# A two-layer streaming encoder: latent-attention heads handled in pairs, softmax totals spread by TensorE, and another order of copies and exponentials on ScalarE

### What is the reference?

```python
SEQ, MLA_HEADS, MLA_NOPE, MLA_ROPE, MLA_V = 512, 8, 64, 32, 64   # CHUNK = 64, Q_BLOCK = 128

def block_causal_attention(q, k, v):        # q, k: 64 + 32 columns a head, v: 64
    ...
    def one_block(args):
        q_blk, qc = args
        s = jnp.einsum('bqhd,bkhd->bhqk', q_blk, k) * scale
        mask = k_chunk[None, :] <= qc[:, None]
        s = jnp.where(mask, s, jnp.finfo(jnp.float32).min)
        p = jax.nn.softmax(s, axis=-1).astype(v.dtype)
        return jnp.einsum('bhqk,bkhe->bqhe', p, v)

def hybrid_mixer(...):
    qh = (rms_norm(mq, mla_q_norm_g) @ mla_w_q_up).reshape(B, S, MLA_HEADS, MLA_NOPE + MLA_ROPE)
    q_pe = apply_rope(qh[..., MLA_NOPE:], cos, sin)
    kvh = (rms_norm(mkv, mla_kv_norm_g) @ mla_w_kv_up).reshape(B, S, MLA_HEADS, MLA_NOPE + MLA_V)
    k_pe = apply_rope(mkr[:, :, None, :], cos, sin)      # one for all heads
    q_mla = jnp.concatenate([qh[..., :MLA_NOPE], q_pe], axis=-1)
    k_mla = jnp.concatenate([kvh[..., :MLA_NOPE], k_pe for every head], axis=-1)
    o_mla = block_causal_attention(q_mla, k_mla, kvh[..., MLA_NOPE:]).reshape(B, S, MLA_WIDTH)
    ...                                                  # o_gla and o_ret: linear attention
    return jnp.concatenate([o_mla, o_gla, o_ret], axis=-1) @ w_out
```

### Which lines change?

The heads are numbered in pairs: step m belongs to head `m // 8 * 2 + m % 2` and block `m % 8 // 2`. The keys of two heads come from one product. The values become the stationary operand and the turned probabilities the moving one, with the two heads on two halves of the output partitions, so that the outputs come out turned; the products of a pair of steps stand together in every second step. TensorE spreads the inverse totals over the partitions, ScalarE copies them, and VectorE multiplies the outputs of two heads by them. The low part of the heads is made on GpSimd. On ScalarE each step's copy of turned probabilities is followed by the exponential of step n+2 in place of n+3. Odd heads have their rotated rows first; q and k have four buffers each, the turned probabilities three. The weights are laid out to match, before the launch.

```diff
+EXP_AHEAD = 2
...
+def head_and_block(m):
+    return m // 8 * 2 + m % 2, m % 8 // 2
+
+def nope_rows(h):
+    return slice(h % 2 * NOPE, (h % 2 + 1) * NOPE)
+
+def rope_rows(h):
+    return slice((1 - h % 2) * NOPE, (2 - h % 2) * NOPE)
...
-        pair_out = (kt_gla, kt_ret)
+        q_of = (qT[:, 0, :], qT[:, 1, :], acc[:], q_spare[:])
+        k_of = (kT[:, 0, :], kT[:, 1, :], sin[:], zg[:])
+        head_share, head_out = (t[:].rearrange("p b f -> p (b f)") for t in (kt_gla, kt_ret))
+        p_of = (probT[:, 0, :], probT[:, 1, :], ks_ret[:])
...
-                    def make_k(h):
-                        pe.wait_ge(q_kept, due(q_kept, h + 1))
-                        pe.wait_ge(q_ready, due(q_ready, h + 1))
-                        at = h * (NOPE + DV)
-                        mm(ps[0:NOPE, QK_BANK, :], wkv[:, at:at + NOPE], ckv[:], start=True, stop=True).then_inc(k_psum, 1)
+                    def make_k(i):
+                        pe.wait_ge(q_kept, due(q_kept, 2 * i + 1))
+                        pe.wait_ge(q_ready, due(q_ready, 2 * i + 1))
+                        mm(ps[:, QK_BANK, :], wkv[:, 2 * i * NOPE:(2 * i + 2) * NOPE],
+                           ckv[:], start=True, stop=True).then_inc(k_psum, 1)
...
-                    def values(m):
-                        h, b = divmod(m, BLK)
-                        pe.wait_ge(turn_kept, due(turn_kept, m + 1))
+                    def values(p):
+                        h, b = head_and_block(2 * p)
+                        pe.wait_ge(turn_kept, due(turn_kept, 2 * p + 2))
                         if b == 0 and h:
 
-                            pe.wait_ge(head_kept, due(head_kept, h))
+                            pe.wait_ge(heads_scaled, due(heads_scaled, h // 2))
                         for kk in range(b + 1):
-                            last = mm(ps[:, OUT_BANK, b * DV:(b + 1) * DV], probT[:, m % 2, kk * P:(kk + 1) * P],
-                                      v_mla[:, kk, h * DV:(h + 1) * DV], start=kk == 0, stop=kk == b)
+                            for e in range(2):
+                                last = mm(ps[e * DV:(e + 1) * DV, OUT_BANK, b * P:(b + 1) * P],
+                                          v_mla[:, kk, (h + e) * DV:(h + e + 1) * DV],
+                                          p_of[(2 * p + e) % 3][:, kk * P:(kk + 1) * P], start=kk == 0, stop=kk == b)
                         last.then_inc(valued, 1)
+                    def spread_shares(i):
+                        pe.wait_ge(share_ready, due(share_ready, i + 1))
+                        if i < HEADS // 2 - 1:
+                            pe.wait_ge(q_kept, due(q_kept, 2 * i + 4))
+                            pe.wait_ge(q_ready, due(q_ready, 2 * i + 4))
+                        for b in range(BLK):
+                            for e in range(2):
+                                at = 2 * b + e
+                                last = mm(ps[e * DV:(e + 1) * DV, QK_BANK, b * P:(b + 1) * P],
+                                          share[:].rearrange("p a b -> p (a b)")[:, at:at + 1].broadcast_to([P, DV]),
+                                          ident[:], start=True, stop=True)
+                        last.then_inc(share_spread, 1)
...
-                    def turn_heads(i, bank):
-                        pe.wait_ge(head_kept, due(head_kept, 2 * i + 2))
-                        if bank == QK_BANK:
-                            pe.wait_ge(k_kept, due(k_kept, min(2 * i + 5, HEADS)))
-                        for b in range(BLK):
-                            last = nc.tensor.transpose(ps[:, bank, b * P:(b + 1) * P], pair_out[i % 2][:, b, :], ident[:])
-                        last.then_inc(heads_turned, 1)
...
                     make_q(1)
                     scores(0)
-                    make_k(1)
                     scores(1)
                     scores(2)
                     for n in range(STEPS):
-                        h, b = divmod(n, BLK)
+                        i = n // 8 + 1
                         turn(n)
-                        if n:
-                            values(n - 1)
-                        if h + 2 < HEADS and b == 1:
-                            make_q(h + 2)
-                        if h + 2 < HEADS and b == 2:
-                            make_k(h + 2)
-                        if h and h % 2 == 0 and b == 3:
-                            turn_heads(h // 2 - 1, QK_BANK)
+                        if n and n % 2 == 0:
+                            values(n // 2 - 1)
+                        if i < HEADS // 2:
+                            if n % 8 == 0:
+                                make_q(2 * i)
+                            elif n % 8 == 2:
+                                make_k(i)
+                            elif n % 8 == 4:
+                                make_q(2 * i + 1)
+                        if n % 8 == 7:
+                            spread_shares(i - 1)
                         linear(n)
                         if n + AHEAD < STEPS:
                             scores(n + AHEAD)
...
                     def exps(m):
-                        width = (m % BLK + 1) * P
+                        width = (head_and_block(m)[1] + 1) * P
                         act.wait_ge(top_ready, due(top_ready, m + 1))
+                        if m >= 16 and m % 8 == 0:
+                            act.wait_ge(share_ready, due(share_ready, m // 8 - 1))
                         if m >= 3:
 
                             act.wait_ge(turned, due(turned, m - 2))
                         af(prob[:, m % 3, 0:width], ps[:, RING[m % 4], 0:width], ACT.Exp, scale=QK ** -0.5,
                            bias=minus_top[:, m % 4:m % 4 + 1],
-                           accum_out=total[:, m // BLK % 2, m % BLK:m % BLK + 1]).then_inc(exped, 1)
+                           accum_out=total[:, m // 8 % 2, m % 8:m % 8 + 1]).then_inc(exped, 1)
 
                     def keep_turn(m):
-                        width = (m % BLK + 1) * P
+                        width = (head_and_block(m)[1] + 1) * P
                         act.wait_ge(turned, due(turned, m + 1))
-                        if m >= 2:
-                            act.wait_ge(valued, due(valued, m - 1))
-                        af(probT[:, m % 2, 0:width], ps[:, RING[m % 4], 0:width], ACT.Copy).then_inc(turn_kept, 1)
-                    def keep_heads(i, bank):
-                        act.wait_ge(heads_turned, due(heads_turned, i + 1))
-                        af(xH[:, i, :], ps[:, bank, :], ACT.Copy).then_inc(headsH_ready, 1)
+                        if m >= 3:
+                            act.wait_ge(valued, due(valued, (m - 3) // 2 + 1))
+                        af(p_of[m % 3][:, 0:width], ps[:, RING[m % 4], 0:width], ACT.Copy).then_inc(turn_kept, 1)
+                    def keep_heads(i):
+                        act.wait_ge(heads_scaled, due(heads_scaled, i + 1))
+                        af(xH[:, i, :], head_out, ACT.Copy).then_inc(headsH_ready, 1)
+                    def keep_shares(i):
+                        act.wait_ge(share_spread, due(share_spread, i + 1))
+                        if i:
+                            act.wait_ge(heads_scaled, due(heads_scaled, i))
+                        else:
+                            act.wait_ge(ds_ready, due(ds_ready, BLK))
+                        af(head_share, ps[:, QK_BANK, :], ACT.Copy).then_inc(share_kept, 1)
...
                     keep_k(0)
                     keep_q(1)
                     exps(0)
-                    keep_k(1)
                     exps(1)
-                    exps(2)
                     act.wait_ge(cleared, due(cleared, 1))
                     for n in range(STEPS):
-                        h, b = divmod(n, BLK)
+                        i = n // 8 + 1
                         keep_turn(n)
-                        if h and h % 2 == 0 and b == 3:
-                            keep_heads(h // 2 - 1, QK_BANK)
-                        if h + 2 < HEADS and b == 1:
-                            keep_q(h + 2)
-                        if h + 2 < HEADS and b == 2:
-                            keep_k(h + 2)
+                        if n + EXP_AHEAD < STEPS:
+                            exps(n + EXP_AHEAD)
+                        if n > 8 and n % 8 == 1:
+                            keep_heads(i - 2)
+                        if n % 8 == 7:
+                            keep_shares(i - 1)
+                        if i < HEADS // 2:
+                            if n % 8 == 0:
+                                keep_q(2 * i)
+                            elif n % 8 == 2:
+                                keep_k(i)
+                            elif n % 8 == 4:
+                                keep_q(2 * i + 1)
+                        if n in (1, 3):
+                            j = n // 2
+                            r = rope_rows(j)
+                            act.wait_ge(kpe_copied, due(kpe_copied, j + 1))
```

(156 more changed lines are left out.)

10 lines of the change are left out of this document (5 added, 5 removed).

### What does the profiler show before the change?

The page is one execution under the profiler, slowest core; times in us unless marked ns, Lnnn a source line. Parts: engine busy times, 40 slices in busy tenths (PEclk is TensorE's granted clock), DMA queues, the critical chain, the costliest instruction groups (busy, mean ns, idle before and its releaser), DMA issues.

```text
span 1933.9 us, 31234 instructions
## 1 busy us (share of the span) xinstructions
PE 1908.1 (99%) x12796; PEld 1711.6 (89%) x12796; DVE 1228.1 (64%) x1631; ACT 792.6 (41%) x1148; POOL 643.1 (33%) x490
## 2 busy tenths in 40 slices
PE   8999999999999999999999999999999999999998
PEld 7999988897678999998899999889967789999886
DVE  6888843533555788872578888344355567888523
ACT  5344433334454444442444444233345544444322
POOL 3666500002330566620045664000022325666000
PEclk9999999999999999999999999999999999999999
DMA  4223333321003123333312333332200122322321
GB/s 154 88 109 108 106 122 123 100 102 44 1 23 131 50 104 108 108 109 131 131 44 89 108 109 109 131 130 95 87 23 3 66 87 86 109 96 99 130 99 66
DMA packets 27228, 179.91 MB, mean 93 GB/s; under 512 B 3283, under 2 KB 3445, under 8 KB 7158
## 3 DMA queue, kind: packets, MB, share of 16 engines
q1 hardware_dynamic: 25618, 173.63, 25.1%
q10 hardware_dynamic: 1508, 4.87, 0.8%
HBM read 176.39 MB, written 2.10 MB: 92 GB/s over the span
## 4 chain that ended last, share of the span: by engine, by line
PE 94%; DVE 2%; ACT 2%; issue 1%; POOL 1%; DMA 0%; SPq 0%; POOLq 0%; DVEq 0%; ACTq 0%
PE ps L467 27%; PE ps L469 27%; PE ps L468 27%; PE ps L839 2%; PE ps L857 1%; PE ps L725 1%; PE ps L479 1%; PE ps L646 1%; PE ps L647 1%; PE ps L648 1%; PE ps L734 1%; PE ps L846 1%; PE ps L761 1%; PE ps L781 0%; PE ps L787 0%
## 5 line engine op out<-in xcount | busy, mean ns | idle before, releaser
L467 PE MATMUL ps<-xH,WH 128*128 128x256 f32 (+2 forms) x1408 | 421.3, 299 | 0.9 <-DVE WL L1415 0.8
L469 PE MATMUL ps<-xH,WL 128*128 128x256 f32 (+2 forms) x1408 | 418.7, 297 | 0.0
L468 PE MATMUL ps<-xL,WH 128*128 128x256 f32 (+2 forms) x1408 | 418.7, 297 | 0.0
L467 PE MATMUL ps<-TH,WH 128*128 128x256 f32 x1216 | 344.1, 283 | 0.0
L469 PE MATMUL ps<-TH,WL 128*128 128x256 f32 x1216 | 344.1, 283 | 0.0
L468 PE MATMUL ps<-TL,WH 128*128 128x256 f32 x1216 | 344.1, 283 | 0.0
L1293 DVE TENSOR_TENSOR WL<-raw,WH 128x2048 fp32r<-128x2048 f32 x62 | 143.4, 2313 | 262.3 <-ACT WH L953 249.6
L467 PEld LDWEIGHTS ps<-xH,WH 128*128 128x128 f32 (+1 forms) x1408 | 268.9, 191 | 9.7 <-issue 2.2
L468 PEld LDWEIGHTS ps<-xL,WH 128*128 128x128 f32 (+1 forms) x1408 | 268.8, 191 | 8.4 <-issue 1.0
L469 PEld LDWEIGHTS ps<-xH,WL 128*128 128x128 f32 (+1 forms) x1408 | 268.8, 191 | 7.7
L468 PEld LDWEIGHTS ps<-TL,WH 128*128 128x128 f32 x1216 | 233.5, 192 | 0.0
(11 more groups left out here) (258 smaller groups left out, 3682.0 us busy)
## 6 DMA issues: line engine op xcount, KB each, us to landing
raw<-stream SPq DMA_DIRECT2D x156, 1024.0 KB, 4.8
norm_g<-norm_gains SPq DMA_DIRECT2D x11, 512.0 KB, 5.3
x<-x_in SPq DMA_DIRECT2D x4, 512.0 KB, 7.2
wq<-w_q_up ACTq DMA_DIRECT2D x4, 512.0 KB
out<-x SPq DMA_DIRECT2D x4, 512.0 KB, 2.7
const<-consts ACTq DMA_DIRECT2D x2, 578.5 KB
wkv<-w_kv_up ACTq DMA_DIRECT2D x2, 512.0 KB
cos<-positions ACTq DMA_DIRECT2D x2, 256.0 KB
```

Of the source, the lines that this page charges most:

```text
L467: mm(dst, wh, xh, start=start, stop=False)
L468: mm(dst, wh, xl, start=False, stop=False)
L469: return mm(dst, wl, xh, start=False, stop=stop)
```

### How long did it take before?

| | |
|---|---|
| time, median of 3 | 1933.88 us (1932.35 to 1935.47) |
| the profiled execution's own time | 1935.69 us |
| its span | 1933.9 us |
| TensorE matmuls busy | 1908.1 us (99%), granted clock 0.996 |
| VectorE, ScalarE, GpSimd busy | 64%, 41%, 33% |
| chain that ended last, by engine | PE 94%, DVE 2%, ACT 2%, issue 1%, POOL 1% |

### What did the forecast say?

The prediction took TensorE to set the pace in the latent heads' steps. Its work falls 8.3 us per layer, 16.6 us for both; with 1 to 2 us of waits per layer, about 19 us less: 1915 us, range 1907 to 1928 us.

### Did it help?

Change in run time: -0.28%.

The median of 20 runs went from 1933.65 us to 1927.7 us; the ratio is 0.9972 with an interval of 0.9966 to 0.9978, so about 5.4 us less. The forecast was 1915 us with 1907 to 1928 us as the range: the median lies just inside its slow edge, with less than a third of the forecast gain of 19 us.

The account below looks back on a forecast made before the run.

Parts of the forecast that it names:

- TensorE's own work: Per layer in the latent heads' steps: values 6.6, keys 4.0, turning 1.8 us less, spreadings 4.1 us more; sum 8.3 us less.
- The values: Their 160 records a layer go from 105 to 64 ns each, as read at L811: 16.8 to 10.2 us.
- The waits: Exponential of step n+2 frees ScalarE's copy of turned probabilities: 1 to 2 us per layer less waiting for TensorE.
- the forecast's 4.1 us: Time per layer that TensorE's loads for the values stood behind ScalarE's copy of turned probabilities.
- its way to the slower side: Values do not overlap, and the new order makes TensorE wait 0.3 us a step: 1950 us; slower by over 0.2%, chance 0.07.
- its main case: Cheaper TensorE products and shorter waits in both layers: about 19 us less, 1915 us; faster by over 0.2%, chance 0.89.

### Why was the prediction right in direction and wrong in size?

The main cause: pairing the heads did take about 6 us of work off TensorE in each of the two layers, but 2.1 us a layer came back as new waits, mostly behind VectorE just ahead of the steps and in the first 15 of them, and 1.7 us as a stretch at half clock in steps 17 to 19. What stayed was 2.2 us a layer (the mixer's tail, the stretch from just ahead of the 32 steps to the next stage, went from 133.0 to 130.7 us) and a ratio of 0.9972, 5.4 us of a forecast 19.

The forecast was 9.8 us less a layer, 8.3 of work and 1.5 of waits. Of the 7.6 us a layer that were missing, 3.6 are in the waits, 2.2 in the work and 1.7 in the clock.

- TensorE's own work, forecast 8.3 us less a layer: 6.1 us measured, as the tail less waits and clock (129.5 to 123.4 us). The mechanism was right. With the values stationary and the two heads on two halves of the output partitions, the products take 64 ns a record as read from another line with that form, in place of 105 ns. The Trainium skill ("TensorEngine Tiling (Array Packing)", When to Use Tiling) names just this, a swap of the operands with two column tiles where the moving side has 64 columns; the trace agrees that it pays, by a factor of 1.65. The size was off in two terms. The values: the short runs cost more than 64 ns a record (0.37 us for 4, 0.59 for 8, 0.81 for 12, 1.02 for 16, so 2.79 us for a pair of heads and 11.2 a layer, not 10.2). And products that the change left alone moved the end on by more in the new order: most query products by 1.91 to 1.93 us in place of 1.77, 0.7 us a layer. The rest of the 2.2 us is not told apart: turning the probabilities took 0.9 us more of the chain of waits that sets the pace, but a run of four records took 0.44 us in both kernels, so it did not get dearer by itself.
- The waits, forecast 1.5 us less a layer and measured 2.1 us more: this is the step that failed. ScalarE's new order took away the wait for turned probabilities, as forecast (2.1 us before, 0.2 us in the kernel before with the order alone; the forecast's 4.1 us were idle time ahead of weight loads, and the products themselves waited 2.1). But all of TensorE's waits together rose from 3.5 to 5.6 us, 4.7 of them behind VectorE. For the masked scores of the linear heads TensorE stood 1.5 us: VectorE takes the rotation of a new query first in a step, and that rotation now waits for ScalarE's copy of the same query; with the linear heads' work put first, 1.1 us of it went. For the states of the linear heads it stood 1.5 us, of which the same edit took only 0.3: a query product that had stood between two shares of their products, and covered VectorE's 1.8 us of updates, is now made ahead of both. And the second head's query is now needed for the second score, 1.3 us; 0.7 us of that went when the rotation no longer waited for the copy. The forecast had named such waits only as its way to the slower side, at 0.3 us a step with no row behind it, and its main case had none of them.
- The clock was not in the forecast at all. Before, a query product of 1.77 us stood between two runs of 16 records with two columns each (the sums of squares of the linear heads' outputs); the change left only a score product and one transpose there, and the granted clock then fell to half for 3.4 us, which lost 1.7 us, in both layers. With the last keys' product put between the runs, it stayed at full rate in both layers, and the mean clock of the timed executions rose from 0.9964 to 0.9977, that of the kernel before (0.9978).
- Removing one of these alone gave nothing that the time shows: with the linear share ahead of the rotation 1.4 us of waits went and 1.7 us more were lost to the clock (ratio 0.9976); with the keys' product moved together with its copies the clock held and a wait of 0.8 us on ScalarE came (0.9973, the tail 0.5 us shorter). With the waits eased on VectorE and only the product moved, the kernel took 1922.86 us, 0.9948, and the tail went from 130.7 to 127.5 us in each layer. That shows that much of the lost gain was in these waits and the clock, and that they interact.
- The two halves of the change are not worth their sum. The new order of ScalarE alone in the kernel before: 0.9985. The pairs with the old order: 1.0005. Both: 0.9972. So the pairs have worth only with the order. With the old one they too took 5.7 us of work off TensorE a layer, but the waits rose by 4.7 us, and 1.7 us went to the clock in the layer that was added up.
- Still open: what decides the clock. In the steps it fell behind the two-column products in both layers of the change and of the two kernels with one wait eased (the linear heads' work put first, the rotation not behind the copy), in one of two layers of the pairs with the old order, and in one of two of the kernel before with the new order. It did not fall in the traced execution of the kernel before, nor in any of four layers with the keys' product between the runs. But in the kernel before with the new order it had fallen already behind the first run, ahead of the query product between them, so what stands there cannot have decided it in that case. Slow stretches come in other places too: at 428 to 440 us of the kernel before the clock fell in a run of 24 records with one column each. That the change brought the fall by taking a product from between the runs is thus likely, but not shown beyond the four layers in which another product put there went with a full clock.
- Also open is what the query's wait for the copy costs in time by itself. Without it 1.6 us of waits a layer went (5.6 to 4.0), and 1.7 us more were lost to the clock (ratio 0.9974).

### What carries over to other kernels?

When work is taken off the engine that sets the pace, write down for each of its waits how much cover the removed work gave, and follow every product to the engine that must have finished ahead of it: here a query product made a step earlier left VectorE's updates of the states uncovered, and a rotation put first on VectorE held up the masks. Swapping the operands so that two 64-column stationary tiles stand side by side took a third off such products here (16.8 to 11.2 us a layer), but it showed in the time only with the copies and exponentials put in another order. And when an edit moves wide products away from between runs of very narrow ones, look at the granted clock there. Judge an edit that eases waits by the clock of the same stretch, as one can hide the other.

### What did the runs show of the hardware that was not expected?

- In the steps a slow stretch of TensorE cost 1.7 us or twice that (3.4 us, with a mean clock of 0.50 over a whole window of 4 us), and no other amount in the eight layers that had one, of 16 traced. It moved the end of the tail by all of it in the kernel before with the new order (132.2 against 130.5 us in its two layers), but by 1.1 of 1.7 us in the pairs with the old order (133.7 against 132.6).
- TensorE was busy throughout by the records (4.00 of 4.00 us) when the clock fell, but with products of two columns ahead of it; being busy in the records was not enough to hold the clock.
- Fewer waits ahead of the narrow products went with a longer slow stretch: 3.4 us lost in place of 1.7 in two kernels, in both layers of each, and a mean clock of 0.9948 and 0.9946 over their timed executions against 0.9964.
